# Order of the first mixer's decay steps, halved weight subtraction, and half-block normalization of x

### Which function is being tuned?

```python
u = rmsnorm(h, norm_mix_pre[l])
proj = u @ w_in
qa, ka, va, ga, za, qs, ks, vs = jnp.split(proj, SPLITS, axis=-1)
...
la_f = heads(jax.nn.log_sigmoid((zf @ w_gu_f + b_g_f).astype(f32)) / GLA_GATE_NORM, GLA_HEADS)
...
b = jnp.cumsum(log_a.reshape(B, H, N, C, dk), axis=3)
b_last = b[:, :, :, -1:, :]
q_dec = q * jnp.exp(b)
k_intra = k * jnp.exp(-b)
k_state = k * jnp.exp(b_last - b)
...
logits = jnp.einsum('bkgncd,bknsd->bkgncs', qb, kb).astype(jnp.float32) * (dh ** -0.5) + bias
m = jnp.maximum(jnp.max(logits, axis=-1, keepdims=True), sink_l)
p = jnp.exp(logits - m)
```

### What does the change do?

Three things. In the start, x's normalization writes each block in two halves with a semaphore step each, ACT copies the first turned block ahead of the second weight rounding, and TensorE turns blocks 2 and 3 after the second and third group of products. The value turn of the attention stands behind the gate's projection tile. In the units, the gate steps stand in a table of unit numbers, and the weight subtraction of a chunk is done in two halves of 1024 elements in two units (for the last chunk both in one unit).

```diff
@@ -543,20 +544,24 @@
 
         def mixer1_steps():
             steps = first_steps(0)
-            steps += [("keys_values", 0), ("split", 4), ("tile", 3, 1)]
+            steps += [("keys", 0), ("split", 4), ("tile", 3, 1), ("values", 0)]
+            gla_first = {3: [("gla_decay", 0)], 6: [("gla_scaled", 0)], 7: [("gla_keys", 0), ("gla_decay", 1)],
+                         8: [("gla_scaled", 1)], 10: [("gla_keys", 1)], 11: [("gla_decay", 2)], 12: [("gla_scaled", 2)],
+                         14: [("gla_keys", 2)], 15: [("gla_decay", 3)], 16: [("gla_scaled", 3)], 17: [("gla_keys", 3)]}
+            gla_last = {2: ("gla_gate", 0), 6: ("gla_gate", 1), 10: ("gla_gate", 2), 14: ("gla_gate", 3)}
             k = 0
             for c in (4, 5, 6, 7, 8):
                 for m, half in enumerate(half_tiles(c)[:2 if c == 8 else 4]):
                     work = [half]
                     if m == 0 and c < 9:
                         work.insert(0, ("split_hi", c + 1))
-                    if m == 1 and c < 9:
-                        work.insert(0, ("split_lo", c + 1))
-                    if k >= 8 and k % 3 == 2:
-                        work.insert(0, ("gla_keys", (k - 8) // 3))
-                    if 4 <= k <= 15:
-                        gla = (("gla_gate", "gla_decay", "gla_scaled")[(k - 4) % 3], (k - 4) // 3)
-                        work.insert(0 if k == 4 else len(work), gla)
+                    if m in (1, 2) and c < 8:
+                        work.insert(0, ("split_lo", c + 1, m - 1))
+                    if m == 1 and c == 8:
+                        work[:0] = [("split_lo", 9, 0), ("split_lo", 9, 1)]
+                    work = gla_first.get(k, []) + work
+                    if k in gla_last:
+                        work.append(gla_last[k])
                     steps += attention_unit(k, work)
                     k += 1
             rest = half_tiles(8)[2:] + half_tiles(9)
@@ -825,16 +830,14 @@
                                 last.then_inc(tile_done[j], 1)
                         if half == 0 and (kh, s) == (0, 0):
                             turn_tables()
-                        if half == 0 and (kh, s) == (0, 1):
-                            turn_first(2)
-                    if half == 0:
-                        turn_first(3)
+                        if half == 0 and (kh, s) in ((0, 1), (1, 0)):
+                            turn_first(2 + kh)
 
             pe.wait_ge(const_in, 16)
             pe.wait_ge(gain1_in, 16)
             for g in range(2):
-                last = pe.matmul(psT[:, g, :], ones[0:1, :], gain_row[:, 512 * g:512 * g + 512], start=True, stop=True)
-            last.then_inc(gain1_ps, 1)
+                pe.matmul(psT[:, g, :], ones[0:1, :], gain_row[:, 512 * g:512 * g + 512], start=True, stop=True)\
+                  .then_inc(gain1_ps, 1)
 
             def turn_tables():
 
@@ -847,13 +850,13 @@
 
             def turn_first(b):
 
-                pe.wait_ge(un1_done, b + 1)
                 if b >= 2:
                     pe.wait_ge(act_lo_done, 2 * (b - (1 if b == 3 else 2)) + 2)
                     if b == 2:
                         pe.wait_ge(vec_done, 1)
                         pe.wait_ge(relf_sb, 1)
                 for g in range(2):
+                    pe.wait_ge(un1_done, 2 * b + g + 1)
                     for k in range(4):
                         last = pe.transpose(first_bank(b, g)[:, k * P:(k + 1) * P],
                                             un1[:, b, (4 * g + k) * P:(4 * g + k + 1) * P], ident[:, :])
@@ -1048,7 +1051,7 @@
                 elif what == "pair":
                     project_queries()
                     last_in_bank.update({0: 0, 1: 1})
-                elif what == "keys_values":
+                elif what in ("keys_values", "values"):
                     if layer == 0:
                         pe.wait_ge(evac_done, 6)
                     else:
@@ -1531,6 +1534,12 @@
                     hi(N_AB, 0)
                 hi_turned(s, NBLK - 1)
 
+            def values_turned(layer):
+
+                act.wait_ge(vT_done, layer + 1)
+                act.activation(VTOK[layer][:, :, :], ps7[:, :].rearrange("p (b n) -> p b n", b=NBLK), ACT.Copy)\
+                   .then_inc(vtok_done, 1)
+
             def mixer_step_act(layer, step):
                 what, i = step[0], step[1]
                 k = 16 * layer + i
@@ -1538,16 +1547,17 @@
...
-                elif what == "keys_values":
+                elif what == "values":
+                    values_turned(layer)
+                elif what in ("keys_values", "keys"):
...
-                    act.wait_ge(vT_done, layer + 1)
-                    act.activation(VTOK[layer][:, :, :], ps7[:, :].rearrange("p (b n) -> p b n", b=NBLK), ACT.Copy)\
-                       .then_inc(vtok_done, 1)
+                    if what == "keys_values":
+                        values_turned(layer)
...
@@ -1625,8 +1635,8 @@
             first_scale(0)
             first_scale(1)
             first_upper(0, 0)
+            first_turned(0)
             first_upper(0, 1)
-            first_turned(0)
             first_turned(1)
             first_scale(2)
             first_upper(1, 0)
@@ -1808,6 +1818,15 @@
                 dve.tensor_tensor(w_lo[:, slot, :, cols], raw[:, slot, :, cols],
                                   w_hi[:, slot, :, cols].bitcast(F32), ALU.subtract).then_inc(lo_done, 1)
 
+            def split_half(c, piece):
+
+                slot, kk = c % 2, slice(4 * piece, 4 * piece + 4)
+                dve.wait_ge(hi_done, c + 1)
+                if piece == 1:
+                    dve.wait_ge(lo_half, c - 4)
+                dve.tensor_tensor(w_lo[:, slot, kk, :], raw[:, slot, kk, :], w_hi[:, slot, kk, :].bitcast(F32),
+                                  ALU.subtract).then_inc((lo_half, lo_done)[piece], 1)
+
             def evacuate(c, j, bank, dst, rows=P):
 
                 if c in (6, 7):
@@ -1930,8 +1949,10 @@
             def mixer_step_dve(layer, step):
                 what, i = step[0], step[1]
                 k = 16 * layer + i
-                if what in ("split", "split_lo"):
+                if what == "split":
                     split(i)
+                elif what == "split_lo":
+                    split_half(i, step[2])
                 elif what in ("wsplit", "lower"):
                     lo(i, step[2])
                 elif what == "wtile":
@@ -2095,11 +2116,12 @@
             def first_normed(b):
 
                 dve.wait_ge(rs1_done, b + 1)
-                if b == 0:
-                    dve.wait_ge(gain1_ps, 1)
-                dve.scalar_tensor_tensor(out=un1[:, b, :], in0=x_tok[:, b, :], scalar=st1[:, b, 1:2],
-                                         in1=psT[:, :, :].rearrange("p g n -> p (g n)"), op0=ALU.mult, op1=ALU.mult)\
-                   .then_inc(un1_done, 1)
+                for g in range(2):
+                    if b == 0:
+                        dve.wait_ge(gain1_ps, g + 1)
+                    cols = slice(512 * g, 512 * g + 512)
+                    dve.scalar_tensor_tensor(out=un1[:, b, cols], in0=x_tok[:, b, cols], scalar=st1[:, b, 1:2],
+                                             in1=psT[:, g, :], op0=ALU.mult, op1=ALU.mult).then_inc(un1_done, 1)
 
             def first_lo_turned(b):
```

More of the change, by code:

```diff
@@ L374, in block_kernel @@
         lo_done = sem("lo_done")
+        lo_half = sem("lo_half")
         tile_done = [sem("tile_done0"), sem("tile_done1")]
```

### Where does the old version spend its time?

One profiled execution on the slowest core, in us unless ns is written; L12 is line 12 of the kernel. 1 busy time (PEld: TensorE's weight loads), 2 busy tenths in 40 slices (PEclk: granted clock), 3 DMA queues, 4 the chain that ended last, 5 costly groups with the idle time before them and its releaser, 6 DMA issues.

```text
span 1007.6 us, 12804 instructions
## 1 busy us (share of the span) xinstructions
PE 980.5 (97%) x5280; PEld 782.7 (78%) x5280; DVE 561.1 (56%) x721; ACT 397.4 (39%) x646; POOL 55.9 (6%) x49
## 2 busy tenths in 40 slices
PE   6999999999999999999999999999999999999997
PEld 4876777878888888888888888877778877667786
DVE  3356777657541244344234375356755568889953
ACT  5144563276432243134214354434564620222541
POOL 4000112000000000000000000003000100100300
PEclk9999999999999999999999999999999999999999
DMA  6942002232233322233222223422041556556112
GB/s 197 148 137 59 20 24 85 85 126 89 96 121 114 126 84 84 84 108 137 90 83 84 84 84 96 167 84 84 1 155 42 194 164 155 133 150 191 43 73 83
DMA packets 63361, 104.83 MB, mean 104 GB/s; under 512 B 3974, under 2 KB 27399, under 8 KB 63176
## 3 DMA queue, kind: packets, MB, share of 16 engines
q1 hardware_dynamic: 62968, 103.77, 32.9%
q10 hardware_dynamic: 336, 0.25, 0.1%
HBM read 99.43 MB, written 4.58 MB: 103 GB/s over the span
## 4 chain that ended last, share of the span: by engine, by line
PE 85%; DVE 9%; ACT 2%; issue 2%; DMA 1%; SPq 0%; DVEq 0%
PE acc L805 25%; PE acc L806 24%; PE acc L807 24%; PE psT L1082 2%; PE acc L1071 1%; PE psT L971 1%; PE ps L1096 1%; DVE wlr L1848 1%; DVE psT L2241 1%; PE psT L950 1%; DMA raw<-in_w_in_dram 1%; PE ps L971 1%; DVE sm L1970 1%; DVE rt L1875 1%; DVE stat L2256 0%
## 5 line engine op out<-in xcount | busy, mean ns | idle before, releaser
L805 PE MATMUL acc<-act_hi,wh 128*128 128x512 f32 x464 | 183.9, 396 | 0.3 <-DVE wlr L1848 0.3
L1848 DVE TENSOR_TENSOR wlr<-wl,wh 128x2048 fp32r<-128x2048 f32 (+1 forms) x66 | 145.2, 2204 | 64.7 <-ACT wh L1472 64.7
L807 PE MATMUL acc<-act_hi,wlr 128*128 128x512 f32 x464 | 181.1, 390 | 0.0
L806 PE MATMUL acc<-act_lo,wh 128*128 128x512 f32 x464 | 180.9, 390 | 0.0
L1472 ACT ACTIVATE wh<-wl 128x2048 fp32r<-128x2048 f32 (+1 forms) x68 | 124.3, 1832 | 60.0 <-DMA wl<-in_w_up_dram 34.2
L805 PE MATMUL acc<-wh,act_hi 128*128 128x512 f32 (+1 forms) x352 | 133.7, 380 | 0.6 <-DVE act_lo L1892 0.6
L807 PE MATMUL acc<-wh,act_lo 128*128 128x512 f32 (+1 forms) x352 | 130.6, 371 | 0.0
L806 PE MATMUL acc<-wlr,act_hi 128*128 128x512 f32 (+1 forms) x352 | 130.4, 371 | 0.0
L805 PEld LDWEIGHTS acc<-act_hi,wh 128*128 128x128 f32 x464 | 87.2, 188 | 22.9 <-issue 4.2
L807 PEld LDWEIGHTS acc<-act_hi,wlr 128*128 128x128 f32 x464 | 87.1, 188 | 18.6
L806 PE MATMUL acc<-wlr,hid_hi 128*128 128x512 f32 x256 | 100.9, 394 | 0.0
(11 more groups left out here) (238 smaller groups left out, 1378.0 us busy)
## 6 DMA issues: line engine op xcount, KB each, us to landing
wl<-in_w_up_dram SPq DMA_DIRECT2D x16, 1024.0 KB, 6.4
wl<-in_w_down_dram SPq DMA_DIRECT2D x16, 1024.0 KB, 6.3
wl<-in_c_w_in_dram SPq DMA_DIRECT2D x20, 512.0 KB, 4.9
raw<-in_w_in_dram SPq DMA_DIRECT2D x18, 512.0 KB, 5.2
shifted<-glu_dram SPq DMA_DIRECT2D x32, 262.0 KB, 4.7
wl<-in_a_w_in_dram SPq DMA_DIRECT2D x8, 1024.0 KB, 6.2
wl<-in_w_out_dram SPq DMA_DIRECT2D x4, 1024.0 KB, 6.3
wl<-in_ab_w_out_dram SPq DMA_DIRECT2D x4, 1024.0 KB, 7.5
```

Of the source, the lines that this page charges most:

```text
L805: pe.matmul(dst, hi, x_hi, start=first, stop=False)
L806: pe.matmul(dst, hi, x_lo, start=False, stop=False)
L807: return pe.matmul(dst, lo, x_hi, start=False, stop=last)
L1848: dve.tensor_tensor(wlr[slot][:, kk, cols], wl[slot][:, kk, cols], wh[slot][:, kk, cols].bitcast(F32), ALU.subtract).then_inc(wlo_done, 1)
```

### What were the times without the change?

| | |
|---|---|
| median of 3 runs | 1011.0 us (1007.82 to 1011.2) |
| the profiled execution, its own time | 1009.43 us |
| its span | 1007.6 us |
| PE busy | 980.5 us (97%) |
| DVE busy | 561.1 us (56%) |
| ACT busy | 397.4 us (39%) |
| PE busy from 5 to 16 us | 7.42 of 11.00 us |
| PE busy from 76 to 165 us | 81.00 of 89.00 us |
| DVE and ACT busy from 76 to 165 us | 62.82 and 50.36 us |

### Did it help?

Run time went down by 1.2%.

The changed kernel takes 996.93 us (median of 4 runs, 996.75 to 998.49) against 1009.88 us of the kernel before (4 runs, 1007.82 to 1011.2; the first three, known to the forecast, had the median 1011.0): a ratio of 0.9877, 95% interval 0.9855 to 0.9899. That is 12.95 us less. Its profiled execution spans 994.9 us. TensorE's matmuls are busy for 979.0 us instead of 980.5, so 11.2 us of the 12.7 us of shorter span are TensorE's idle time, which fell from 27.1 to 15.9 us.

What follows compares the result with a forecast made beforehand. The prediction took TensorE to bound the kernel nearly everywhere, with only its idle time in the first mixer to win: 3.4 us in the start plus 3.7 us in the attention units, together 7.1 us, for 1004 us, between 1000 and 1008.5.

Steps and rivals of the forecast that it cites:

- TensorE's idle time was what could be won: First mixer: TensorE bounds nearly everywhere, so only its idle time there can be won, and that gain should reach the end.
- The start: Stretch before the attention units: earlier first product, block 3's wait and the value copy's wait, together 3.4 us won.
- The first product of all: In the start: would come at about 15.2 us instead of 16.31, a gain of 1.1 us.
- Block 3: In the start: turned one group earlier, it has time to be copied and split, so 1.5 us of waiting go.
- The turning of the values: In the start: the 0.8 us wait for the value copy is filled by the tile put in front.
- The units: Attention units: moved gate steps and halved, spread subtractions would win 3.7 us of TensorE's waits.
- the forecast gain of 7.1 us: Whole kernel: 3.4 us from the start and 3.7 us from the attention units.
- the sum to take from: Attention units: softmax waits of 4.1 us and turned-probability waits of 2.1 us, 6.2 us in all.
- the discount to 60%: Attention units: only about 60% of the 6.2 us, 3.7 us, was taken, as later gates may still collide.
- Why the chain would shorten: Attention units, ACT and DVE: first gate two units earlier, subtraction and decay in different units, subtractions halved; 3.7 us.
- The way to a slower kernel: Units: gate work before DVE's tile evacuations holds TensorE about 1 us in each of twelve pieces, about 1016 us; slower: 0.03.

### Why was the prediction wrong in its size, and where it was right?

**The main cause of the 12.95 us.** About two thirds, 8.5 us, come from the new schedule in the attention units, the stretches in which each unit joins one attention step with a tile of the projection: with the start changed and the units as before the kernel took 1005.44 us, with both 996.93. Most of the 8.5 us hang on one thing: the three DVE instructions of a gate's decay step (2.6 us) now stand ahead of the evacuation, DVE's copy of the finished projection tile. With them put back behind it, and all else as changed, the kernel took 1004.02 us, so 7.1 us are lost. DVE works through its list in order. Behind the evacuation the decay waits for a tile that it doesn't need: in the four units with a decay DVE stood idle for 1.64, 1.77, 1.44 and 1.75 us, 6.6 us together, and the decay then ran while the next softmax waited behind it. Ahead of the evacuation the decay fills that idle time. The Trainium skill, page Perfetto Trace Analysis, section Tensor Engine Instruction, says that ACT, DVE and GpSimd are strict FIFO; the timeline with the decay put back agrees, as the decay never slipped past the waiting copy.

**That TensorE's idle time was what could be won, and that it would carry to the end: right, but for 1.5 us.** TensorE's busy time fell by these 1.5 us, its idle time by 11.2 us, and the lead of 12.9 us at the end of the units was still 12.7 us at the last turning of normalized rows.

**The start, forecast at 3.4 us: right, a little small.** With the start changed alone the kernel gained 3.7 us (1009.14 to 1005.44), and in the trace of the changed kernel the first product of unit 0's tile came 4.5 us earlier. The first product of all gained 1.9 us, where 1.1 had been forecast, and about 0.2 us of that is chance: TensorE's first instruction began at 5.03 us instead of 5.25, and in the other kernels with the same start this varied from 5.0 to 5.3 us. The rest has two parts that were not run apart: the turning of block 0 no longer stood behind a whole normalized row and began at 8.73 instead of 10.46 us, and ACT's first copy of block 0 came at 9.95 us, ahead of the second weight rounding (11.51), where before it came at 13.16 us behind that rounding (12.20). Block 3, turned a group earlier, lost its wait of 1.5 us, as forecast, and by the first query copy 1.9 us more had been won. The turning of the values, put behind a projection tile, lost its wait of 0.8 us, and the wait behind it, for the copy of the gate's tile, grew from 0.2 to 0.5 us.

**The units, forecast at 3.7 us: this term was mis-sized, at 8.5 us measured.** Of the 5.9 us by which the forecast gain of 7.1 us fell short, 4.8 us lie here. Two steps failed. The first was the sum to take from: the forecast counted TensorE's waits for softmax (4.1) and for ACT's copy of the turned probabilities (2.1), 6.2 us, and left out 1.4 us in which it waited for a spread copy, DVE's layout of a block's reciprocal softmax sums; together they are 7.6 us, and all went. The second was the discount to 60%, a guess made because later gates "may still collide": none of these waits was left in the changed kernel. The 0.9 us from 7.6 to 8.5 belong to no wait that the views list.

**Why the chain would shorten: half right.** The forecast saw that ACT's and DVE's work between two softmaxes made TensorE wait, and gave three reasons why it would wait less: the first gate two units earlier, subtraction and decay in different units, and each subtraction halved. The place of the decay in its unit was not among them. The halves hardly matter: with whole subtractions and all else as changed the kernel took 997.77 us; with halves and the gate steps in their old units and places 1005.07 us, against 1005.44 with whole subtractions and the same old gate steps. Different units do little by themselves: with them, and the decay behind the evacuation, the kernel took 1004.02 us. What the first gate's move is worth was not measured alone.

**The way to a slower kernel pointed at the cause with its sign reversed.** The forecast's strongest way to a slower kernel was that gate work ahead of the evacuations would hold TensorE by about 1 us in each of twelve pieces. In unit 3 the evacuation does come 1 us later than with the decay put back behind it (78.19 against 77.22 us), but TensorE had no wait for it. What DVE does next, the softmax of the next unit and the spread copy for which TensorE otherwise waited, came 1.6 us earlier.

**What stays open.** The unit numbers matter too, and not as a separate term: with the decay ahead of the tile but in its old units the kernel took 1001.2 us, 4.3 us above the changed one, while with the decay behind the tile the new units were worth 1.05 us (1005.07 - 1004.02), which is not clear of noise. In the old units the softmax waits were still 3.5 us. Which of the other moves makes the 4.3 us, the first gate's two units earlier, the room between gate and decay, or the scaled step's place, was not told apart. Nor is it shown how much of the 7.1 us is DVE's later start and how much a collision with GpSimd that comes with it: with the decay put back, two of the three spread copies for which TensorE waited took 1.46 and 1.35 us instead of 0.43, beside a GpSimd product. In the changed kernel one still took 1.32 us, and TensorE did not wait for it. In the start, the halved rows and the order of ACT's copies were not run apart.

### What carries over to other kernels?

On an engine that works in order, put what depends on nothing new ahead of the instruction that waits for another engine: look in its timeline for the idle time before an evacuation and for ready work behind it. To size such a move, add up all waits of the bounding engine in the stretch, whatever releaser each names (here 7.6 us under three names went together), and ask how much of the moved work fits into the idle times of the late engine (here 6.6 us in four). Halving a 2.29 us instruction gave 0.8 us here with the new order and 0.4 us with the old, neither clear of noise.

### What did the runs show of the hardware that had not been expected?

A tiny DVE instruction can last as long as a GpSimd one beside it. The negation of the softmax maxima, 128x2, mostly takes 0.17 us; in the attention units of the kernel before, three of the sixteen took 1.19, 0.52 and 1.02 us. The first, from DVE's timeline of that kernel:

```profile
99.21 0.95 DVE L1970 TENSOR_REDUCE sm<-lg 128x2 f32<-128x770 f32 x1
100.20 1.19 DVE L1971 TENSOR_SCALAR sm<-sm 128x2 f32<-128x2 f32 x1
```

and from GpSimd's:

```profile
100.08 1.28 POOL L1353 TENSOR_TENSOR sq_sum<-ka,sq 128x512 f32<-128x512 f32 x1
```

The small one ends at 101.39 us, GpSimd's at 101.36, while the reduction at 99.21, beside GpSimd's other product, kept its 0.95 us. The Trainium skill, page SBUF — State Buffer, section "SBUF: two separate sides", says that a GpSimd instruction and a DVE instruction in a two-port mode, or with two SBUF inputs where GpSimd reads SBUF, take a shared pair of ports under an exclusive lock for the whole instruction. The end times agree with such a lock: the other two negations also ended within 0.03 us of a GpSimd product. The kernel before had the first and the last of the three on the chain that ended last, so these collisions were part of TensorE's waits for softmax. The change did not do away with them: two negations still took 0.67 and 0.95 us (at 91.24 and 103.15 us), but TensorE no longer waited behind them.
